# Reordering the units of a memory cross-attention stage: softmax normalization and transposes side by side, one head's value products earlier

### Which function is being tuned?

```python
def memory_cross_attention(hn, mn, wq, wk, wv, wo, qn, kn):
    B, L, _ = hn.shape
    M = mn.shape[1]
    q = rmsnorm((hn @ wq).reshape(B, L, X_HEADS, X_HEAD_DIM), qn)
    k = rmsnorm((mn @ wk).reshape(B, M, X_HEADS, X_HEAD_DIM), kn)
    v = (mn @ wv).reshape(B, M, X_HEADS, X_HEAD_DIM)
    s = jnp.einsum("blhd,bmhd->bhlm", q, k).astype(F32) * (X_HEAD_DIM ** -0.5)
    p = jax.nn.softmax(s, axis=-1).astype(v.dtype)
    o = jnp.einsum("bhlm,bmhd->blhd", p, v).reshape(B, L, D_MODEL)
    return o @ wo
```

### Which lines change?

In the plan of the cross stage, `xnrm` and `xtr` of a head become neighbours (`turned`). For head 0 the pair stands where `xtr` stood; `xnrm` stood further ahead, before the third head's first projection. For head 1 the pair stands behind the scores of head 2, for head 2 behind the last projection of head 3, for head 3 behind the value products of head 2. The value products of head 0 move from behind the transposes of head 1 to ahead of the sums of squares of head 2, and the first projection of head 3 moves from ahead of those sums to behind the transposes of head 1. The units themselves are the same.

```diff
--- before.py
+++ after.py
@@ -499,6 +499,9 @@
             return [proj("xq", l, hd, kk, src=H, w=[(*B, "xq", 2 * hd + kk)]) for kk in range(2)] + [
                 Unit("xqss", l, hd, pj=True)]
 
+        def turned(hd):
+            return [Unit("xnrm", l, hd), Unit("xtr", l, hd, t=True)]
+
         def values(hd):
             out = []
             for dc in range(2):
@@ -507,12 +510,9 @@
 
         q = [xq(hd) for hd in range(4)]
         sc = [Unit("xsc", l, hd, s=True) for hd in range(4)]
-        nrm = [Unit("xnrm", l, hd) for hd in range(4)]
-        tr = [Unit("xtr", l, hd, t=True) for hd in range(4)]
-        out = after_norm(x, q[0][0]) + [q[0][1], q[1][0], q[0][2], sc[0]]
-        out += [q[1][1], nrm[0], q[2][0], q[1][2], tr[0], sc[1]]
-        out += [q[2][1], nrm[1], q[3][0], q[2][2], sc[2], tr[1], *values(0), nrm[2], q[3][1], tr[2], q[3][2], sc[3]]
-        out += [*values(1), nrm[3], *values(2), tr[3], *values(3)]
+        out = after_norm(x, q[0][0]) + [q[0][1], q[1][0], q[0][2], sc[0], q[1][1], q[2][0], q[1][2]] + turned(0) + [sc[1], q[2][1]]
+        out += values(0) + [q[2][2], sc[2]] + turned(1) + q[3][:2] + turned(2) + [q[3][2], sc[3]]
+        out += values(1) + values(2) + turned(3) + values(3)
         return out + out_product(x, "xo", l, "b", ("YX", l))
 
     def mlp(l, aux):
```

### Where does the old version spend its time?

One profiled execution on the slowest core, in us unless ns is written; L12 is line 12 of the kernel. 1 busy time (PEld: TensorE's weight loads), 2 busy tenths in 40 slices (PEclk: granted clock), 3 DMA queues, 4 the chain that ended last, 5 costly groups with the idle time before them and its releaser, 6 DMA issues.

```text
span 3652.3 us, 41410 instructions
## 1 busy us (share of the span) xinstructions
PE 3475.4 (95%) x15784; PEld 2742.4 (75%) x15784; DVE 1633.3 (45%) x2605; ACT 1372.6 (38%) x2076; POOL 1742.7 (48%) x1336
## 2 busy tenths in 40 slices
PE   8999999999999988999999999999789999999999
PEld 6778787777777676668787788877666787878887
DVE  5365334457335885434434321258845334343020
ACT  3333543233543333443345322233344333443231
POOL 4444244544334674224362555656632444536564
PEclk9999999999999999989899999999999999999999
DMA  4322224222224232211252333322321113424222
GB/s 155 103 71 90 75 90 150 98 84 90 81 70 157 98 107 76 75 52 67 84 169 91 118 114 102 117 102 90 102 83 61 58 63 134 150 85 138 98 96 93
DMA packets 128846, 359.56 MB, mean 98 GB/s; under 512 B 16766, under 2 KB 17086, under 8 KB 128648
## 3 DMA queue, kind: packets, MB, share of 16 engines
q1 hardware_dynamic: 128648, 356.91, 29.0%
HBM read 322.24 MB, written 25.17 MB: 95 GB/s over the span
## 4 chain that ended last, share of the span: by engine, by line
PE 80%; DVE 9%; ACT 3%; issue 2%; POOL 2%; DMA 1%; SPq 1%; DVEq 0%; ACTq 0%; POOLq 0%
PE B L841 24%; PE B L843 23%; PE B L842 23%; PE B L885 2%; PE B L1003 1%; PE B L981 1%; SPq L2239 1%; POOL WSP L1518 1%; DVE HY L1624 1%; PE B L1144 1%; PE B L1105 1%; DVE B L1621 1%; PE B L1162 1%; POOL FACC L1568 1%; POOL FP L1561 1%
## 5 line engine op out<-in xcount | busy, mean ns | idle before, releaser
L1518 POOL TENSOR_TENSOR WSP<-WRAW,WSP 128x512 fp32r<-128x512 f32 x1088 | 1432.7, 1337 | 1687.9 <-ACT WSP L1177 1687.6
L841 PE MATMUL B<-H,WSP 128*128 128x512 f32 x2496 | 1011.6, 405 | 49.1 <-POOL WSP L1518 22.4
L843 PE MATMUL B<-H,WSP 128*128 128x512 f32 x2496 | 982.4, 394 | 0.0
L842 PE MATMUL B<-H,WSP 128*128 128x512 f32 x2496 | 982.3, 394 | 0.0
L1177 ACT ACTIVATE WSP<-WRAW 128x1024 fp32r<-128x1024 f32 (+1 forms) x600 | 584.1, 977 | 722.4 <-PE B L843 548.1
L841 PEld LDWEIGHTS B<-H,WSP 128*128 128x128 f32 x2496 | 475.5, 191 | 192.3 <-issue 61.4
L842 PEld LDWEIGHTS B<-H,WSP 128*128 128x128 f32 x2496 | 476.2, 191 | 102.5 <-issue 7.3
L843 PEld LDWEIGHTS B<-H,WSP 128*128 128x128 f32 x2496 | 474.9, 190 | 102.8
L1621 DVE TENSOR_TENSOR B<-B,RN 128x512 f32<-128x512 f32 x194 | 134.8, 696 | 521.1 <-PE B L843 521.0
L841 PE MATMUL B<-YM,WSP 128*128 128x512 f32 x512 | 199.4, 389 | 0.0
L843 PE MATMUL B<-YM,WSP 128*128 128x512 f32 x512 | 199.2, 389 | 0.0
(11 more groups left out here) (422 smaller groups left out, 5409.3 us busy)
## 6 DMA issues: line engine op xcount, KB each, us to landing
WRAW<-in_wb SPq DMA_DIRECT2D x318, 512.0 KB, 3.5
WRAW<-in_wa SPq DMA_DIRECT2D x154, 512.0 KB, 3.5
WRAW<-in_wa SPq DMA_DIRECT2D x48, 256.0 KB, 2.5
WRAW<-in_wb SPq DMA_DIRECT2D x48, 256.0 KB, 2.6
WRAW<-in_wd SPq DMA_DIRECT2D x16, 512.0 KB, 3.7
QA<-RXA SPq DMA_DIRECT2D x64, 64.0 KB, 2.0
PA<-xs SPq DMA_DIRECT2D x16, 256.0 KB, 2.7
xs<-PA SPq DMA_DIRECT2D x16, 256.0 KB, 4.3
```

The lines of the kernel that those rows point to most:

```text
L841: e.matmul(o, L[0], R[0], start=first, stop=False)
L842: e.matmul(o, L[0], R[1], start=False, stop=False)
L843: return e.matmul(o, L[1], R[0], start=False, stop=last)
L1518: x = e.tensor_tensor(WSP[:, i % NSP, 1, c:c + CUT], WRAW[:, i % NRAW, c:c + CUT], WSP[:, i % NSP, 0, c:c + CUT].bitcast(fp32), ALU.subtract)
```

### How long did it take before?

| | before |
|---|---|
| median of 3 runs | 3647.25 us (3647.17 to 3654.29) |
| the profiled execution | 3654.29 us, span 3652.3 us |
| TensorE matmul busy | 3475.4 us (95%) |
| TensorE weight load busy | 2742.4 us (75%) |
| VectorE busy | 1633.3 us (45%) |
| ScalarE busy | 1372.6 us (38%) |
| GpSimd busy | 1742.7 us (48%) |
| chain that ended last, TensorE's share | 80% |
| TensorE in 3195 to 3256 us (cross stage, second layer) | 58.28 of 61.00 us busy |

### Did it help?

The kernel now needs 0.83% more time.

The changed kernel takes 3678.76 us (median of 4 runs, 3675.24 to 3684.36) against 3647.36 us before (median of 4 runs): 31.4 us more, ratio 1.0083 with a 95% interval of 1.0065 to 1.0100. The forecast was slower, by 21.3 us; the time lies 1.8 us above the upper bound of 3677.

What follows compares the result with a forecast made beforehand. TensorE, 95% busy, was taken to bound the kernel. Four waits (4.0, 2.5, 1.5, 2.7 us) gave 10.7 us per layer, 21.4 for both: 3647.25 + 21.4 = 3668.7; predicted 3668.5 us, between 3658 and 3677.

Steps and rivals of the forecast that it cites:

- four waits per layer: Cross-attention stage: four new TensorE waits for late normalizations, 10.7 us per layer, 21.4 us for both layers.
- nothing given back behind it: Behind the cross-attention stage: no slack to take the loss back, as the output product is TensorE-bound again.
- the one of head 2: Third wait: transposes follow the last query projection's scaling and a normalization, partly hidden; put at 1.5 us.
- head 0: First wait: normalization after head 1's norm factors, transposes start near 1966.0 instead of 1962.0; 4.0 us.
- head 1: Second wait: normalization after head 2's score maxima and negated bias, transposes start at 1985.0 instead of 1982.5; 2.5 us.
- head 3: Fourth wait: normalization after head 2's last split, transposes near 3252.4 instead of 3249.3, 0.4 given back; 2.7 us.
- the price of a wait: Cross-attention stage: multiplications, weights and tiles stay the same, so only the four waits' lengths count, 10.7 us per layer.
- The moved value products: Head 0's value products, moved ahead of the third head's sums of squares: should cost nothing, lasting 3.6 us.
- The way to a faster kernel that the prediction named: Cross-attention stage: normalizations away from GpSimd's traffic and earlier value products shorten present waits more; near 3644 us, faster 0.02.

### Why was the prediction wrong?

The kernel became slower because VectorE normalizes each head only after work that it doesn't depend on, so that TensorE waits at the transposes, and because TensorE's clock is granted at half behind three of the four waits. Over the two layers the waits are 20.1 us and the lower clock lengthened the matmuls by 13.6 us, of which 12.0 us went away when the waits were filled with extra matmuls. With only VectorE's order changed, and TensorE, ScalarE and GpSimd as before, the kernel took 3683.52 us against 3648.04 us; with only the order of the products changed it took 3649.02 us, the same as before.

**The direction and the place were right.** The prediction said slower, by four waits per layer in the cross stage, and nothing given back behind it. The stage alone grew from 132.70 and 131.03 us to 149.29 and 148.24 us, 33.8 us between the two profiled executions; the medians differ by 31.4 us. From the end of the second layer's stage, where TensorE starts the matmuls of the next norm factor, to the end of the span both executions take 348.1 us (3652.3 less 3304.18, 3679.5 less 3331.40): nothing was given back there.

**The four waits were sized well.** Three were computed as the moment when VectorE gets to the normalization, plus its length, less the moment when the transposes started before; the one of head 2 was put at 1.5 us without a sum, and that it came near is partly luck. By how much each moved TensorE in the trace of the first layer (us, before, then after):

| transposes of | foretold | shown by the trace | how it is read |
|---|---|---|---|
| head 0 | 4.0 us | 3.85 us | start of the sums of squares ahead to the transposes: 1.70, then 5.55 |
| head 1 | 2.5 us | 2.41 us | start of the scores ahead to the transposes: 3.54, then 5.95 |
| head 2 | 1.5 us | 1.21 us | last projection matmul to the sums of squares: 2.22, then 3.43 |
| head 3 | 2.7 us | 2.60 us | last value product ahead to the next value products: 4.15, then 6.75 |

The sum is 10.1 us a layer, foretold as 10.7. When matmuls of constants filled most of each wait, so that mainly its length was left as a loss, the stage stood 10.0 us above the kernel before in the first layer, where the scores of head 3 took 5.39 us in both.

**The step that failed is the price of a wait.** The prediction took a wait of TensorE to cost its own length: the matmuls behind it were assumed to last what they did before. They didn't. Behind the first wait of 3.71 us the transposes took 1.97 instead of 1.07 us and the scores 4.71 instead of 3.62 us; behind the third wait the sums of squares took 3.26 instead of 1.95 us; behind the last waits, of 2.83 and 0.84 us, the value products took 6.68 instead of 3.70 us. The granted clock in those rows is 0.50 to 0.68, where 0.50 is 1.2 GHz and 1.00 is 2.4 GHz. Over the two layers such rows lasted 13.6 us longer than before, next to 20.1 us of waits, and no term of the sum held it. Traffic can't be the cause in the last stretch: at 0.51, DMA moved nothing and GpSimd was idle. And it isn't the order: with the waits filled by extra matmuls, and everything else of the changed kernel in place, the value products took 3.67 us at 1.00, the stage was 12.0 us shorter over the two layers, and the kernel took 3663.43 instead of 3678.76 us with more work done. The remaining 1.6 us are scores of head 3 in the second layer, which stayed slow with the waits filled; they are not shown to come from the waits.

The Trainium skill, page "TensorE: Matmul & The Clock Gate", section "Part 1: The HAM clock gate", says that the engine's unthrottled clock has to be held up by activity and that the other level is half of it. This trace agrees: 0.50 and 1.00 are the levels reached, and filling the waits alone brought 1.00 back behind the first and the last of them.

**The moved value products cost nothing, as foretold**: alone they gave a ratio of 0.9999 (0.9990 to 1.0009). The way to a faster kernel that the prediction named, that early value products and normalizations away from GpSimd's work would shorten the stage, had a true part, as the four multiplications of head 0's normalization fell from 3.63 us to 1.14 us in the first layer once they ran while GpSimd was idle. But before, TensorE waited for VectorE only 2.6 us a layer in the stage, 0.6 us of that for a normalization, and the late place cost more than the quicker work could save.

**The range was too narrow for this.** Its upper end, 3677 us, allowed 8 us for all errors, and the missing term is larger. What stays open is why the scores of head 3 run at a lower clock in some layers whatever the kernel: 0.67 in the first layer before, behind sixteen matmuls of one column and without a wait of more than 0.6 us near them, and 1.00 in the second layer with the same order of work. No run settles it.

### What carries over to other kernels?

On engines that work in order, put a short operation that another engine will need where its input is ready, not beside its consumer: 1.14 us of VectorE work placed behind something unrelated cost TensorE up to 3.85 us at each place. When a change makes TensorE wait two or three microseconds at a time, price the wait and then look at the granted clock of the stretch behind it: here matmuls slowed behind the waits added 12.0 us to 20.1 us of waits. To tell the two apart, fill the wait with harmless matmuls that end before it does.

### What did the hardware show that was not expected?

Not every wait lowered the clock. In the first layer after the change a wait of 2.25 us ahead of the second transposes was followed by a stretch at 1.00; a wait of 2.12 us ahead of the third, with transposes and sixteen one-column matmuls behind it, was followed by a stretch at 0.50. Matmuls of constants put into the waits, whose result is overwritten, were enough to keep the clock at 1.00 behind the first and the last wait: 44 matmul records of 0.59 us, whose results nothing reads, made the cross stage 12.0 us shorter over the two layers.
